# Expert weights in loads of 22528-byte rows: gate and up joined, the down tiles in four parts

## The edit

Gate and up rows of one chunk of channels become one row of 2 x 11264 = 22528 bytes; the 22 down tiles are cut in four parts of 5.5 tiles, also 22528 bytes a partition. One input `expert_w` holds both, arranged on the host. An expert then has 8 + 4 = 12 loads, and the ring six slots of 22528 bytes, four in `ring` and two in `work`. The slots are waited for and freed by load, so half as often, and the conditions of the first six loads are set anew. The spare matmuls of the last expert become four ahead of each of four loads, instead of `tiles - 1` ahead of each of eight.

```diff
-DOWN_SLOTS = [(0, 3), (3, 3), (6, 3), (9, 3), (12, 3), (15, 3), (18, 2), (20, 2)]
+DOWN_LOADS = 4
+DOWN_UNITS = len(DOWN_TILES) * NG // DOWN_LOADS
...
-WIDE = 12
+WIDE_SLOT = 2 * FF
+EXPERT_LOADS = DK + DOWN_LOADS
+WIDE = 6
+READY = 12
 FIRST_WIDE = DK + 3
-WIDE_USES = 3 * DK * NE
+WIDE_USES = EXPERT_LOADS * NE
+WIDE_RING = SLOTS * SLOT - 4 * WIDE_SLOT
+WIDE_AT = [("ring", WIDE_RING + 3 * WIDE_SLOT), ("ring", WIDE_RING + 2 * WIDE_SLOT), ("work", 0), ("work", WIDE_SLOT),
+           ("ring", WIDE_RING), ("ring", WIDE_RING + WIDE_SLOT)]
...
-            return (n - FIRST_WIDE + FIRST_WIDE % SLOTS) % WIDE
+            return READY - WIDE + (n - FIRST_WIDE) % WIDE
...
+def wide_slot(k, i):
+
+    where, at = WIDE_AT[i % WIDE]
+    return {"ring": k.ring, "work": k.work}[where][:, at:at + WIDE_SLOT]
...
+    last = base + per * NE - WIDE
+    for i, (where, at) in enumerate(WIDE_AT):
+        if where == "ring":
+            k.use.hold([c for c in range(SLOTS) if c * SLOT < at + WIDE_SLOT and at < (c + 1) * SLOT], last + i)
...
             for n in range(per):
-                s = slot(k, base + n)
-                ready = k.ready(base + n)
                 if isinstance(e, int) and n < WIDE:
-                    if Ring.slot_of(base + n) < 3:
-                        sync.wait_ge(k.slot_freed, k.use.freed[base + n])
-                    elif Ring.slot_of(base + n) < SLOTS:
+                    if n == 0:
                         sync.wait_ge(k.slot_freed, DK)
+                    elif n == 1:
                         sync.wait_ge(mix_put, 2)
+                    elif WIDE_AT[n][0] == "work":
+                        sync.wait_ge(mix_put, 2 + HC)
                     else:
-                        sync.wait_ge(mix_put, 2 + HC)
+                        sync.wait_ge(k.slot_freed, DK + 3)
                 else:
                     sync.wait_ge(k.slot_freed, e * per + (base + n - WIDE + 1))
-                if n < 2 * DK:
-                    w, kk = (w_gate, w_up)[n % 2], n // 2
-                    sync.dma_start(s[:, 0:FF], w[0, bass.ds(e, 1), kk * P:(kk + 1) * P, :].rearrange("e p f -> p (e f)")).then_inc(ready, 16)
-                else:
-                    first, tiles = DOWN_SLOTS[n - 2 * DK]
-                    sync.dma_start(s[:, 0:tiles * D], w_down[bass.ds(e, 1), first * P * D:(first + tiles) * P * D]
-                                   .rearrange("e (p f) -> p (e f)", p=P)).then_inc(ready, 16)
+                sync.dma_start(wide_slot(k, n), expert_w[bass.ds(e, 1), n].rearrange("e p f -> p (e f)")).then_inc(k.ready(base + n), 16)
...
+                pe.wait_ge(k.ready(base + kk), e * again[kk] + mark[kk])
+                weights = wide_slot(k, kk)
                 for w in range(2):
-                    n = 2 * kk + w
-                    pe.wait_ge(k.ready(base + n), e * again[n] + mark[n])
                     for half in range(2):
                         for g in range(NG):
+                            at = w * FF + g * FG + half * FH
                             last = pe.matmul(k.ps[32 * g:32 * g + CAP, 2 * w + half, 0:FH],
-                                             k.xin[:, kk, 0:CAP] if first_one else xe[:, kk, :],
-                                             slot(k, base + n)[:, g * FG + half * FH:g * FG + (half + 1) * FH],
+                                             k.xin[:, kk, 0:CAP] if first_one else xe[:, kk, :], weights[:, at:at + FH],
                                              start=(kk == 0), stop=(kk == DK - 1))
-                    if n < 2 * DK - 1:
-                        last.then_inc(k.slot_freed, 1)
+                if kk < DK - 1:
+                    last.then_inc(k.slot_freed, 1)
...
-            for n, (first, tiles) in enumerate(DOWN_SLOTS, 2 * DK):
+            for n in range(DK, per):
                 if last_one:
-                    keep_busy(k, pe, 3, tiles - 1)
+                    keep_busy(k, pe, 3, 4)
                 pe.wait_ge(k.ready(base + n), e * again[n] + mark[n])
-                for i in range(first, first + tiles):
+                for unit in range(DOWN_UNITS):
+                    i, j = divmod((n - DK) * DOWN_UNITS + unit, NG)
                     g, m = DOWN_TILES[i]
-                    for j in range(NG):
-                        last = pe.matmul(k.ps[32 * j:32 * j + CAP, 6, 0:256], hidT[:, m, 32 * g:32 * g + CAP],
-                                         slot(k, base + n)[:, (i - first) * D + j * 256:(i - first) * D + (j + 1) * 256],
-                                         start=(i == 0), stop=(i == len(DOWN_TILES) - 1))
+                    last = pe.matmul(k.ps[32 * j:32 * j + CAP, 6, 0:256], hidT[:, m, 32 * g:32 * g + CAP],
+                                     wide_slot(k, n)[:, unit * 256:(unit + 1) * 256],
+                                     start=(i == 0), stop=(i == len(DOWN_TILES) - 1))
                 if n < per - 1:
                     last.then_inc(k.slot_freed, 1)
```

More of the change, by code:

```diff
@@ L112, in __init__ @@
     def __init__(self):
-        self.marks = [0] * WIDE
-        self.last = [-1] * WIDE
+        self.marks = [0] * READY
+        self.last = [-1] * READY
         self.mark = {}
@@ L217, in setup @@
     k.vector_order, k.pool_order = InOrder(sem("vector_order")), InOrder(sem("pool_order"))
-    k.slot_ready = [k.sem(f"slot_ready{i}") for i in range(WIDE)]
+    k.slot_ready = [k.sem(f"slot_ready{i}") for i in range(READY)]
     k.ready = lambda n: k.slot_ready[Ring.slot_of(n)]
@@ L236, in slot @@
     s = Ring.slot_of(n)
-    if s >= SLOTS:
-        return k.work[:, (s - SLOTS) * SLOT:(s - SLOTS) * SLOT + width]
     return k.ring[:, s * SLOT:s * SLOT + width]
+def wide_slot(k, i):
+    where, at = WIDE_AT[i % WIDE]
+    return {"ring": k.ring, "work": k.work}[where][:, at:at + WIDE_SLOT]
 def area(core, at, width, /, **shape):
@@ L1172, in routing, with experts @@
     return Stage(tensor, scalar, vector, gpsimd)
-def experts(k, base, w_gate, w_up, w_down, final_norm_g, rates):
+def experts(k, base, expert_w, final_norm_g, rates):
     nc = k.nc
@@ L1190, in experts @@
     mix_put = sem("mix_put")
-    per = 3 * DK
+    per = EXPERT_LOADS
     mark = [k.use.landing(base + n) for n in range(per)]
@@ L2882, in program @@
         route = routing(k, n_out)
-        expert_loads, expert_stage = experts(k, n_experts, t["w_gate"], t["w_up"], t["w_down"],
-                                             t["final_norm_g"], Rates(k))
+        expert_loads, expert_stage = experts(k, n_experts, t["expert_w"], t["final_norm_g"], Rates(k))
         stages += [joined(joined(first, route), joined(expert_stage, experts_combine(k)))]
-        more_loads, more_stages = second(k, t, n_experts + 3 * DK * NE, out["out"])
+        more_loads, more_stages = second(k, t, n_experts + EXPERT_LOADS * NE, out["out"])
         stages += more_stages
@@ L2991, in laid_out @@
              for g, m in DOWN_TILES]
-    out["w_down"] = np.concatenate([np.stack(tiles[first:first + n], 2).reshape(NE, -1) for first, n in DOWN_SLOTS], 1)
+    gate, up = (np.asarray(a[n][0]).reshape(NE, DK, P, FF) for n in ("w_gate", "w_up"))
+    down = np.stack(tiles, 2).reshape(NE, P, DOWN_LOADS, WIDE_SLOT).transpose(0, 2, 1, 3)
+    out["expert_w"] = np.concatenate([np.concatenate([gate, up], 3), down], 1)
     out["final_norm_g"] = by_channel(a["final_norm_g"])
@@ L2996, in laid_out @@
     return out
-WHOLE = ["x", "filt_w1", "filt_w2", "filt_w3", "w_out", "w_router", "w_gate", "w_up",
+WHOLE = ["x", "filt_w1", "filt_w2", "filt_w3", "w_out", "w_router",
          "ple_w_gate_2",
```

## What the kernel has to compute

```python
cap = EC_CAPACITY_FACTOR * L // N_EXPERTS            # 2 * 256 // 16 = 32
g, idx = lax.top_k(aff.transpose(2, 0, 1), cap)
xin = h[bi, idx]                                     # 32 tokens of 1024 per expert

def expert(args):
    xe, wg, wu, wd = args                            # 1024x2816, 1024x2816, 2816x1024
    a = jnp.einsum('bcd,df->bcf', xe, wg)
    u = jnp.einsum('bcd,df->bcf', xe, wu)
    return jnp.einsum('bcf,fd->bcd', jax.nn.silu(a) * u, wd)

out = lax.map(expert, (xin, w_gate, w_up, w_down))
```

## Where the time went without the edit

| what | value |
|---|---|
| the three runs | 2596.68, 2598.63, 2600.48 us |
| profiled execution: span | 2596.0 us |
| TensorE busy over the span | 2183.3 us (84%) |
| DMA, slices 5 to 23 of 40 (260 to 1493 us) | digit 9 in all, 424 to 426 GB/s |
| granted TensorE clock in 700 to 780 us | 0.59, with TensorE busy 56.65 of 80 us |
| DMA share, granted clock in 211 to 222 us | 1.01, 1.00 |
| DMA share, granted clock in 222 to 230 us | 0.36, 0.97 |
| DMA share, granted clock in 240 to 250 us | 1.01, 1.00 |
| largest items of the chain of waits | TensorE 47%, DMA 40% |
| median time from issue to landing of a gate or up load | 33 to 35 us |
| packets, bytes of the queue that carries the weights | 78920, 750.21 MB |

### Its profile

How to read it: one execution, slowest core, us unless ns; L and a number is a source line. 1 busy time by engine, 2 the same in 40 slices (tenths; PEclk the granted TensorE clock), 3 DMA queues, 4 the chain that set the end, 5 groups by cost and what they waited for, 6 DMA issues and landing times.

```text
span 2596.0 us, 34580 instructions
## 1 busy us (share of the span) xinstructions
PE 2183.3 (84%) x14130; PEld 1327.7 (51%) x14130; DVE 852.4 (33%) x1499; ACT 692.7 (27%) x1218; POOL 207.2 (8%) x220
## 2 busy tenths in 40 slices
PE   7999776676667766676776889999999999999999
PEld 6765222212222122221222368887888788886887
DVE  5353000000000000000000058674665666664665
ACT  3432000000000000000000055442654655554554
POOL 2110000000000000000000069000000000150000
PEclk8999656656665566655556799999999999999999
DMA  5138999999999999999999955531755454333540
GB/s 205 55 134 357 424 425 426 425 426 425 426 426 425 426 426 425 426 425 426 426 425 425 425 217 185 194 146 66 279 184 181 171 184 171 148 138 122 195 176 23
DMA packets 80440, 753.55 MB, mean 290 GB/s; under 512 B 9991, under 2 KB 10152, under 8 KB 16936
## 3 DMA queue, kind: packets, MB, share of 16 engines
q1 hardware_dynamic: 78920, 750.21, 70.9%
q10 hardware_dynamic: 1440, 2.23, 0.3%
HBM read 751.36 MB, written 1.05 MB: 290 GB/s over the span
## 4 chain that ended last, share of the span: by engine, by line
PE 47%; DMA 40%; DVE 5%; SPq 4%; ACT 1%; issue 1%; PEldq 0%; POOL 0%; POOLq 0%; ACTq 0%; PEld 0%; DVEq 0%
DMA ring<-in_w_gate 30%; PE ps L1601 13%; PE ps L1612 9%; DMA ring<-in_w_down 8%; PE ps L1603 6%; PE ps L1254 3%; PE ps L433 2%; SPq L1215 2%; SPq L1218 2%; PE ps L2295 2%; PE ps L2467 1%; DMA ring<-in_w_up 1%; PE ps L2061 1%; PE ps L962 1%; PE ps L982 1%
## 5 line engine op out<-in xcount | busy, mean ns | idle before, releaser
L1254 PE MATMUL ps<-ring,arena 128*32 128x352 f32 x3072 | 466.4, 756 | 166.6 <-DMA ring<-in_w_gate 88.7
L1601 PE MATMUL ps<-hsplit,w 128*128 128x512 f32 x1408 | 500.2, 398 | 0.0
L1603 PE MATMUL ps<-hsplit,w 128*128 128x256 f32 x1408 | 394.8, 280 | 0.0
L1254 PEld LDWEIGHTS ps<-ring,arena 128*32 128x32 f32 x3072 | 111.3, 153 | 511.8 <-DMA ring<-in_w_gate 184.7
L1299 ACT ACTIVATE arena<-ps 128x352 f32<-128x352 f32 x32 | 13.1, 461 | 1138.4 <-PE ps L1254 1138.4
L1601 PEld LDWEIGHTS ps<-hsplit,w 128*128 128x128 f32 x1408 | 264.5, 188 | 64.3
L1311 DVE TENSOR_TENSOR arena<-arena,ps 128x352 f32<-128x352 f32 x32 | 15.2, 517 | 797.6 <-ACT arena L1299 797.6
L1603 PEld LDWEIGHTS ps<-hsplit,w 128*128 128x128 f32 x1408 | 265.8, 189 | 3.1
L1612 PE MATMUL ps<-w,hidsplit 128*128 128x512 f32 x1056 | 255.6, 391 | 0.1
L1650 DVE TENSOR_TENSOR w<-ring,w 128x1024 fp32r<-128x1024 f32 x168 | 211.1, 1259 | 26.1 <-ACT w L1646 26.1
L1612 PEld LDWEIGHTS ps<-w,hidsplit 128*128 128x128 f32 x1056 | 192.0, 188 | 41.2 <-issue 0.5
(11 more groups left out here) (448 smaller groups left out, 2488.5 us busy)
## 6 DMA issues: line engine op xcount, KB each, us to landing
ring<-in_w_gate SPq DMA_DIRECT2D x96, 1408.0 KB, 35.0
ring<-in_w_up SPq DMA_DIRECT2D x96, 1408.0 KB, 35.1
ring<-in_ffn_w SPq DMA_DIRECT2D x88, 1536.0 KB, 6.7
work<-in_w_down SPq DMA_DIRECT2D x64, 1536.0 KB, 36.7
ring<-in_w_down SPq DMA_DIRECT2D x32, 1536.0 KB, 35.0
work<-in_w_up SPq DMA_DIRECT2D x32, 1408.0 KB, 33.2
work<-in_w_gate SPq DMA_DIRECT2D x32, 1408.0 KB, 34.3
ring<-in_w_down SPq DMA_DIRECT2D x32, 1024.0 KB, 35.0
```

Source lines behind the costliest of these rows:

```text
L1254: last = pe.matmul(k.ps[32 * g:32 * g + CAP, 2 * w + half, 0:FH], k.xin[:, kk, 0:CAP] if first_one else xe[:, kk, :], slot(k, base + n)[:, ...
L1601: pe.matmul(k.ps[:, bank(c, w), :], k.w13[:, b, w, 0, kk, :], k.hsplit[:, :, kk, :], start=(kk == 0), stop=False, skip_group_check=True)
L1603: last = pe.matmul(k.ps[:, bank(c, w), 0:S], k.w13[:, b, w, 1, kk, :], k.hsplit[:, 0, kk, :], start=False, stop=(kk == DK - 1), skip_group ...
```

## A guess before measuring

The prediction took the experts' stage to be bound by its weight transfers; -9 us for fewer rows, +1.3 for the later restart and +1.7 at the end gave -6 us, so 2592.5 us, range 2582 to 2603.

## Timing with the edit

The edit saved 0.59% of the run time.

The kernel takes 2582.58 us, the median of four runs (2580.81 to 2585.69), beside 2597.65 us for the kernel before, run beside it (four runs, 2596.68 to 2600.48): 15.1 us less, a ratio of 0.9941 with a 95% interval of 0.9928 to 0.9954. The span of the profiled execution is 2579.4 us, against 2596.0 us.

The account below looks back on a forecast made before the run.

Parts of the forecast that it names:

- The stage is bound by its transfers, and TensorE waits before each load: Stage of the experts: all sixteen DMA engines busy from about 234 us to near 1500 us, TensorE waiting before each load.
- A row costs about 6 ns beside its bytes, so 1488 rows fewer per engine save 9 us: Expert weight stream after the first twelve loads: 2976 rows per engine become 1488, at 6 ns each 9 us less.
- The stream restarts 1.3 us later, when both halves are consumed: Start of the expert stage: the first refill waits for both gate halves instead of one, 1.3 us later.
- The last load leaves 44 matmuls instead of 16, 1.7 us more: End of the expert stage: 44 matmuls (about 2.8 us) instead of 16 (1.07 us) follow the last landing, 1.7 us more.
- A slot is still requested some 30 us ahead, so the stalls at an expert's turn stay hidden: Ring of weight slots: requests still go out some 30 us ahead, so stalls between experts stay hidden; no term in the sum.
- The way to the other side: Strongest rival: long rows save nothing, half clock makes the last 44 matmuls and sum 4 us longer, 2606 us; slower 0.10.

## Review

### Why the prediction was right, and where its sum was too small

The main cause of the 15.1 us is that half as many rows cross the DMA engines, and a row costs 9.4 ns beside its bytes. In the saturated stream the bytes of one new load took 6.785 us before and 6.710 us after, and 179 of them make 13.4 us. With the rows cut back to 11264 bytes, and everything else of the change kept, the kernel took 2598.63 us against 2596.87 us before, and the spacing was 6.786 us. The forecast was 2592.5 us, 6 us less than before, with a range of 2582 to 2603; the time of 2582.58 us lies at its lower edge. Direction and mechanism held; the size did not. That the time fell inside the range, by 0.58 us, owes something to luck: two of the four runs (2580.81 and 2581.41 us) lie below it.

- *The stage is bound by its transfers, and TensorE waits before each load.* Right: TensorE waits before nearly every load in both traces. Its busy time fell by 123 us over the span (2183.3 to 2060.1), but that is not the reason for the gain: with the rows cut back to 11264 bytes it stayed low in the stage (240.75 of the 400 us from 700 to 1100, beside 247.09 after the change and 279.32 before), and the gain was gone. The DMA engines stayed fully busy at 430 instead of 425 GB/s.
- *A row costs about 6 ns beside its bytes, so 1488 rows fewer per engine save 9 us.* This is the term that was sized too small. It was read from two loads of 8192-byte rows beside eleven of 11264-byte rows, too few to say more than 3 to 11 ns. The two figures it used, 423.4 and 310 ns a row, give 7.7 ns; the forecast said about 7 and then reckoned with 6, for which it gave no reason. The runs give 9.3 ns (four rows of 5632 bytes instead of one, 224 ns for 24 rows) and 9.5 ns (two of 11264, 76 ns for 8): 1488 times 9.4 ns is 14.0 us. By the Trainium skill, page "DMA: Bandwidth & Descriptors", section "Where 436 GB/s comes from", the 16 ports together carry 435.2 GB/s. An estimate from that figure, 27.2 GB/s for each of the 16 engines, is 414 ns for the bytes of an 11264-byte row, which leaves 9 ns of the 423 measured. The traces agree: a new row took 6710/8 = 839 ns, and less 9.4 ns for the row its 22528 bytes took 829 ns, 27.2 GB/s.
- *The stream restarts 1.3 us later, when both halves are consumed.* Too much. From the first matmul of the first expert to the first chunk of the second, the stretch was 0.05 us shorter instead of the 0.53 us that seven loads save in rows, so the restart cost 0.5 us. The issue of the first refill roughly agrees: it came 2.00 us after that first matmul before the change and 2.64 us after it now. The first 32 matmuls took 2.57 us where they had taken 3.12, at a granted clock of 1.00 in 230 to 235 us instead of 0.71, so waiting for all of them cost less than it would have at the old pace.
- *The last load leaves 44 matmuls instead of 16, 1.7 us more.* Right for that term: 2.78 against 1.07 us. But the end of the stage as a whole became 2.5 us shorter, as two steps behind it ran at the full clock: the sum over the experts took 3.70 us instead of 5.09, and the router transposes 3.81 instead of 6.66. The forecast held the clock of these steps constant.
- *A slot is still requested some 30 us ahead, so the stalls at an expert's turn stay hidden.* Right: the median from issue to landing was 35.7 us, and the DMA share read 1.00 from 240 to 1470 us.
- *The way to the other side: long rows move in pieces, and the clock drops ahead of the last matmuls, 2606 us.* Neither half came. The packet count fell by the rows taken away, and the clock read 1.00 through the end of the stage. The second half is a real danger, though: with the spare matmuls ahead of the last four loads left out, the last 44 took 5.25 us and the router transposes 6.62, and the one run took 2586.88 us.

In the profiled executions the terms are: start of the first expert -0.76, the restart with its first loads -0.05, the stream -13.41, the end of the stage -2.55, the rest +0.17 us, together -16.6; the medians differ by 15.1. The first of them need not belong to the change. The mixer's last eight matmuls ahead of the experts took 3.13 us before and 2.11 us after, at the higher clock, which is more than the whole 0.76; yet with the spare matmuls left out at the far end of the stage the same eight took 3.52 us. Over the profiles of four kernels with the changed instructions ahead of the stage (rows of 22528, 11264 and 5632 bytes, and no spare matmuls) the experts began between 228.12 and 231.67 us, beside 231.75 before. Nor is it settled how much of the clock at the end belongs to the change. The sum over the experts took 3.70 us in all four, but the transposes took 3.81, 3.81 and 5.44 us with rows of 22528, 11264 and 5632 bytes and the same instructions there, so part of those 2.5 us may be the luck of one execution; and with rows of 11264 bytes the medians showed nothing of it.

### What to carry to other kernels

Where the DMA engines are busy without a gap, the bytes are not the whole cost: count the rows per engine and multiply by the cost of a row, here 9.4 ns, 2.2% of an 11264-byte row and 1.1% of a 22528-byte one. The 9.4 ns were measured for rows of 5632 to 22528 bytes. To measure that cost, fetch the same bytes in two or four pieces a row and compare the spacing of the loads over hundreds of them; one pair of landings is too coarse. Make fewer and longer rows where the slots allow it, keep all 128 partitions in each load (pairs of 64 ran here at half the rate), and look at what TensorE's clock does in the few steps behind the last load, where the profiles here differ by some 5 us.

### What the runs showed of the hardware

- In a saturated stream over 16 DMA engines the time of a load was linear in its rows: 6.710, 6.786 and 6.934 us for 2.88 MB in 8, 16 and 32 rows per engine. The number of loads, 12 or 24 an expert at the same rows, changed nothing (6.786 and 6.785 us), although each load adds 16 small packets.
- Loads of 64 partitions, issued in pairs for the lower and the upper half, ran at 214 GB/s where loads of 128 partitions ran at 430, and the kernel took 3863.11 us. The DMA share reads 1.00 all the same: a busy engine is no engine at its rate. The Trainium skill, page "SBUF — State Buffer", section "Door 1: The DMA port swizzle (why `[64,N]` ≈ `[32,N]`)", says that partitions 0 to 63 reach eight of the sixteen ports and gives about 218 GB/s as the limit; the trace agrees with 214. By the same page, section "Can I just issue two DMAs to hit both halves?", two such loads in flight do not add up. This run bears it out: both halves were queued together, and a slot took 13.48 us to fill where one load of 128 partitions took 6.71.
- TensorE's granted clock in the stage rose from 0.59 to 0.74 (700 to 1100 us) with the same matmuls, when 16-matmul bursts every 3.39 us became 32-matmul bursts every 6.70 us. With 32-matmul bursts every 13.48 us, in the run with pairs of 64-partition loads, it read 0.64. That the rhythm of the bursts is what moved it was not tested by itself. It bought nothing inside the stage, as TensorE was waiting there.
